# Reordering a chunked recurrence: next level's masked product in the slot of the inverse, groups ten slots apart

## The diff under test

The masked product of every level but the first moves from a beat of its own into the beat of the level before, behind that level's inv_x and inv_t (the last one takes r0 with it). The inverse has six beats instead of ten and a group 29 instead of 33. A new group begins every ten slots instead of twelve.

```diff
--- before.py
+++ after.py
@@ -64,7 +64,7 @@
 AHEAD = 3
 NSMALL = 1160
 LEVELS = (2, 4, 8, 16, 32)
-OFFSET = 12
+OFFSET = 10
 AHEAD_BEATS = 7
 UP_PIECE = 75
 GU_PIECE = 56
@@ -169,8 +169,12 @@
     for n in range(len(LEVELS)):
         last = n == len(LEVELS) - 1
         banks_a, banks_x, banks_t = (b0,), (b0,) if n else (6,), (b0,) if n == 0 or last else (6,)
-        out += [[("inv_a", g, n, banks_a)] + ([("r0", g, (6,))] if last else []),
-                ([] if last else [("inv_x", g, n, banks_x)]) + [("inv_t", g, n, banks_t)]]
+        first = [("inv_a", g, n, banks_a)] + ([("r0", g, (6,))] if last else [])
+        if n:
+            out[-1] += first
+        else:
+            out.append(first)
+        out.append(([] if last else [("inv_x", g, n, banks_x)]) + [("inv_t", g, n, banks_t)])
     out += [[("wu", g, (b0, b1))], [("mq", g, (b0, b1))], [("oo", g, ())]]
     out += [[("link", g, i, (4 + i % 2,) if i < NC - 1 else ())] for i in range(NC)]
     if g == GROUPS - 1:
```

## What the kernel has to compute

```python
def wkv7_scan(r, w, k, v, kk, a, reverse):
    def step(state, inp):
        r_t, w_t, k_t, v_t, kk_t, a_t = inp
        sa = jnp.einsum('bhij,bhj->bhi', state, -kk_t)
        state = (state * w_t[:, :, None, :] + sa[..., None] * (kk_t * a_t)[:, :, None, :]
                 + v_t[..., None] * k_t[:, :, None, :])
        return state, jnp.einsum('bhij,bhj->bhi', state, r_t)
...
y = direction(0, False) + direction(1, True)
```

## Where the time went without the edit

| what | before |
|---|---|
| median of 3 runs | 3975.27 us (3974.74 to 3975.91) |
| the profiled execution's own time | 3977.9 us |
| its span in the trace | 3976.1 us |
| TensorE busy (PE) | 3783.7 us, 95% |
| VectorE busy (DVE) | 1684.3 us, 42% |
| ScalarE busy (ACT) | 1439.1 us, 36% |
| mean granted TensorE clock | 0.984 |
| chain that ended last | PE 84%, DVE 8%, ACT 3%, issue 2% |

### One profiled run, no edit

How to read it: one execution, slowest core, us unless ns; L and a number is a source line. 1 busy time by engine, 2 the same in 40 slices (tenths; PEclk the granted TensorE clock), 3 DMA queues, 4 the chain that set the end, 5 groups by cost and what they waited for, 6 DMA issues and landing times.

```text
span 3976.1 us, 67100 instructions
## 1 busy us (share of the span) xinstructions
PE 3783.7 (95%) x28976; PEld 3059.2 (77%) x28976; DVE 1684.3 (42%) x2714; ACT 1439.1 (36%) x2442; POOL 1388.7 (35%) x581
## 2 busy tenths in 40 slices
PE   8888999999999889999999989999999999999999
PEld 7777778788887776688888776777888777787887
DVE  5554541577145554603682257414111376332112
ACT  3354252232323442523223243634222436424222
POOL 4001324434442002244444354133444443244443
PEclk9999999999999999999999999999999999999999
DMA  3001222276220002122473221112222221122222
GB/s 143 2 4 45 82 75 85 85 251 222 93 87 33 4 4 91 66 85 106 161 269 123 93 85 64 43 64 101 92 99 88 103 85 39 51 103 84 86 101 90
DMA packets 37150, 356.65 MB, mean 90 GB/s; under 512 B 4224, under 2 KB 4352, under 8 KB 17920
## 3 DMA queue, kind: packets, MB, share of 16 engines
q1 hardware_dynamic: 19584, 278.93, 18.9%
q10 hardware_dynamic: 17280, 73.48, 5.2%
HBM read 350.29 MB, written 2.10 MB: 89 GB/s over the span
## 4 chain that ended last, share of the span: by engine, by line
PE 84%; DVE 8%; ACT 3%; issue 2%; POOL 1%; DMA 1%; DVEq 0%; SPq 0%; PEldq 0%; ACTq 0%; PEld 0%; POOLq 0%
PE banks L757 23%; PE banks L759 23%; PE banks L758 22%; PE banks L1110 10%; PE banks L2151 3%; ACT arena L1471 1%; ACT arena L2304 1%; PE banks L2233 1%; POOL ring_r L855 1%; DMA ring<-stream 1%; DVE arena L1949 1%; DVE arena L2628 1%; PE banks L1217 0%; DVE arena L2627 0%; DVE arena L1843 0%
## 5 line engine op out<-in xcount | busy, mean ns | idle before, releaser
L855 POOL TENSOR_TENSOR ring_r<-ring,hi_ring 128x1024 fp32r<-128x1024 f32 x490 | 1202.4, 2458 | 2252.0 <-ACT hi_ring L846 2250.9
L757 PE MATMUL banks<-xT_r,ring_r 128*128 128x512 f32 (+1 forms) x2480 | 955.6, 385 | 25.8 <-issue 14.1
L759 PE MATMUL banks<-xT_r,hi_ring 128*128 128x512 f32 x2096 | 829.2, 396 | 0.0
L758 PE MATMUL banks<-x_lo_r,hi_ring 128*128 128x512 f32 x2096 | 825.4, 394 | 0.0
L846 ACT ACTIVATE hi_ring<-ring 128x1024 fp32r<-128x1024 f32 x490 | 511.3, 1047 | 734.0 <-DMA ring<-stream 289.2
L757 PEld LDWEIGHTS banks<-xT_r,ring_r 128*128 128x128 f32 x2480 | 472.5, 191 | 124.5 <-issue 26.7
L759 PEld LDWEIGHTS banks<-xT_r,hi_ring 128*128 128x128 f32 x2096 | 396.1, 189 | 94.1
L758 PEld LDWEIGHTS banks<-x_lo_r,hi_ring 128*128 128x128 f32 x2096 | 398.2, 190 | 90.3 <-issue 3.3
L1110 PE MATMUL banks<-arena 64*64 64x64 f32 (+4 forms) x7456 | 350.0, 246 | 53.0 <-DVE arena L1843 23.8
L1471 ACT ACTIVATE arena<-banks 128x512 f32<-128x512 f32 x366 | 214.7, 595 | 413.8 <-PE banks L759 255.2
L757 PE MATMUL banks<-hi_ring,pairs 128*128 128x512 f32 x864 | 341.8, 396 | 4.0 <-POOL ring_r L855 4.0
(11 more groups left out here) (263 smaller groups left out, 5504.1 us busy)
## 6 DMA issues: line engine op xcount, KB each, us to landing
ring<-stream SPq DMA_DIRECT2D x132, 2048.0 KB, 7.7
arena<-ada ACTq DMA_DIRECT2D x96, 512.0 KB, 4.9
arena<-ln_rows ACTq DMA_DIRECT2D x5, 1024.0 KB, 7.7
arena<-edge ACTq DMA_DIRECT2D x4, 1024.0 KB, 5.1
arena<-edge ACTq DMA_DIRECT2D x2, 1792.0 KB, 8.3
arena<-pack ACTq DMA_DIRECT2D x2, 1485.0 KB, 6.6
arena<-pack ACTq DMA_DIRECT2D x2, 1200.5 KB, 5.5
x<-x_in SPq DMA_DIRECT2D x4, 512.0 KB, 7.4
```

What stands on the lines that cost most here:

```text
L757: first = nc.tensor.matmul(out_, left[1], right[0], start=start, stop=False)
L758: low = nc.tensor.matmul(out_, left[0], right[1], start=False, stop=False)
L759: return first, low, nc.tensor.matmul(out_, left[0], right[0], start=False, stop=stop)
L855: nc.gpsimd.tensor_tensor(feed.raw(n, ring_r), feed.raw(n), feed.hi(n).bitcast(F32), ALU.subtract).then_inc(split_lo, 1)
```

## Forecast, written ahead of the run

The prediction took TensorE, in fixed program order, to set the recurrence's pace, so only its waits could change. Its terms gave +1.5 us per group, times 16 groups +24 us; it named 3996 us, range 3964 to 4014 us.

## Measured

The edit cost 0.92% of the run time.

The changed kernel took 4016.1 us, median of 5 runs (4004.3 to 4026.9), against 3975.3 us before (3974.7 to 3983.3). The ratio is 1.0092, 95% interval 1.0077 to 1.0108, so it is slower by about 37 us. Measured again later, beside the kernel before, it was 1.0092 (1.0058 to 1.0125).

The account below looks back on a forecast made before the run.

Parts of the forecast that it names:

- The ceiling on what could be won: TensorE's waits in the recurrence: at most about 3 us per group, some 45 us over 8 groups in 2 layers.
- The needless slot boundary: Masked product's slot boundary in the inverse: needless except at the first level; there wait grows 0.3 to 0.7 us per group.
- The first mask: Mask handoff in the inverse: next group's preparation no longer stands behind the first masked product, +0.45 us.
- The gram: Gram wait, 0.74 us, grows by about 0.4: the last level has one product ahead of it, the fourth had two.
- The rest of the handoffs: A preparation burst on ScalarE and the denser gram and WU slots add perhaps 0.3 us per group.
- waits for the later levels' masks: Mask handoff in the inverse keeps its boundary but loses fillers: one link falls to a level instead of two.
- The forecast's own sum: Recurrence: +1.5 us per group, times 16 groups +24 us; lead and tail of single links taken as zero.
- The way to the other side: Three groups overlapping in some slots fill mask and gram waits: up to 1.5 us per group gone, 3951 us; faster 0.24.

## Afterwards

### Why the prediction was right, and where its size fell short

**Direction and mechanism: right.** The forecast was that TensorE sets the pace in the recurrence in a fixed program order, that only its waits can change, and that they would grow. In layer 0's recurrence TensorE's busy time moved by 1.6 us and its idle time by 11.0 us (33.9 to 44.9), so that the layer took 260.1 us instead of 247.5 us. The main cause of the measured outcome is this: in the new order of TensorE's work, handoffs between TensorE and VectorE or ScalarE lost the work that stood between them. Three sites hold 9.5 of the 11.0 us. One comes from the merge itself, the copy ahead of the second level's masked product. The other two, the first level's mask and the gram's operands, come from the way ten slots line the next group up with the merged inverse: with the merge kept and the groups twelve slots apart their waits were 0.5 us and nil. The ceiling on what could be won was too low, about 3 us a group: idle time before was 33.9 us in 8 groups, 4.2 each.

**The needless slot boundary: right in the main.** The forecast was that the masked product that is moved forward waits only at the second level, 0.7 us instead of 0.3, and at the later levels for nothing, as the other product covers the copy. In the program the second level's product takes the bank that inv_t of the first level has just filled, so it waits for the last of the two copies. After the change it waited 0.72 us in every group, against 0.25 to 0.29 before (0.73 in the first). The third level's did not wait; the fourth's did, 0.16 to 0.25 us in six groups, which the forecast had at nothing. All waits for ScalarE copies together rose by 3.2 us a layer, 0.4 us a group; 0.4 had been forecast. With the second level's product alone put back into a beat of its own they fell from 8.5 to 4.5 us.

**The first mask: right in size.** The forecast was +0.45 us a group, because the next group's prep no longer stands behind the first masked product; measured +4.0 us in 8 groups, 0.5 each. With the matrix products of prep moved back there this wait fell from 4.6 to 0.5 us.

**The gram: about right.** The forecast was +0.4 us a group for the wait of the next group's gram for its prepared operands, as only one product of the last level stands ahead of it; measured +2.3 us in 8 groups, 0.3 each. With prep_b and prep_ar one beat earlier the wait vanished, and layer 0 took 255.3 us instead of 260.1.

**The rest of the handoffs: right in sum, not shown in its parts.** The forecast was 0.3 us a group for a burst of preparation on ScalarE and for denser slots; outside the three sites idle time rose by 1.5 us in 8 groups, 0.2 each, and no row ties it to either. The waits for the later levels' masks, said to lose a filler, did not grow (11.4 and 11.2 us). The total came to 11.0 us of idle time in 8 groups, 1.4 each, against 1.5.

**The size of the whole: too low.** The forecast's own sum, 24 us, gives 3999 us; it named 3996, which is 21 us above before, and gave no reason for the step down. Measured was +37 us by the ratio (1.0092, interval 1.0077 to 1.0108); that is 4011.8 us, inside the range of 3964 to 4014, while the median of the runs, 4016.1 us, is 2 us above it. The term that was missing is the granted clock: the forecast counted every wait and put no price on time at 1.2 GHz.

What this time costs shows in two traces of the changed kernel. In layer 0, 21 us more at 1.2 GHz made the recurrence 5.5 us longer (265.6 against 260.1 us): busy time rose by 7.6 us and idle time fell by 2.1, so the waits became shorter there. In layer 1, 24 us more made it 7.9 us longer (298.0 against 290.1 us). That is about 0.3 us for each us. The mean clock over the changed kernel's first five runs was 0.982, against 0.985 over 20 runs of the kernel before; that is about 28 us more at the lower level, worth some 8 us (an estimate from these figures). The waits' share is twice the 12.6 us of layer 0, where the changed kernel ran at the full clock, about 25 us. Together that is 33 us, within the interval of the ratio (31 to 43 us). The clock also explains why the profiled run's layer 1 lengthened by 23.1 us and layer 0 by 12.6: idle time rose by 9.5 and 11.0 us, but busy time by 13.6 and 1.6 us, as TensorE stood at 1.2 GHz for some 31 us of layer 1.

The Trainium skill, "TensorE: Matmul & The Clock Gate", section "HAM oscillation — how this bites in real kernels", says that idle gaps of TensorE send it back to the lower rate. The trace agrees as far as it goes: the clock of layer 1 fell after 4 us in which TensorE was busy for 2.26 us. The Trainium skill, "TensorE: Matmul & The Clock Gate", section "Terms", puts the loss at the time spent there times one half. By that figure the 21 and 24 us would cost an estimated 10 and 12 us; measured were 5.5 and 7.9 us, and the measurement decides.

**The way to the other side: half true.** The case against the forecast was that three groups in one slot fill the waits. They do: with the merge alone, at the old spacing of twelve slots, the kernel took 4089.4 us (ratio 1.0267) and idled for 70.5 us in layer 0; at ten slots it is 44.9 us. The merge alone costs far more than the whole change, and the closer spacing pays back about two thirds. The forecast came out near because it was drawn up for both parts together, slot against slot, and some of that was luck: reckoned in the same way, the merge alone was expected at 3990 to 4005 us, 84 us too low at the top of the range. That reckoning did not follow ScalarE's order, where a burst of exponentials got ahead of the copy that the next product (wu) needs. This wait, up to 2.6 us a group, holds under half of the 36.6 us of idle time that the merge alone added to layer 0; over a third more were waits for VectorE that had not been priced.

**What stays open.** With the second level's product put back and prep's products moved back, all three sites' waits fell (the gram's to nil) and 22 of the 37 us came back, some of it by a higher clock. TensorE still idled for 39.0 us in layer 0, against 33.9 before. Moving prep alone brought nothing that can be measured, as other waits rose by 4.6 us. So the sites are where the time is spent, but they are not independent: the order as a whole sets the sum. The old order of beats with the groups ten slots apart was not run, so what the closer spacing does without the merge is not known. That the waits bring on the lower clock fits the kernel with the most idle time, which had the lowest clock (0.973 to 0.978 with the merge alone). It does not fit all: with prep_b and prep_ar one beat earlier there was less idle time in layer 0 (40.7 us) than with the change and nearly the same clock (0.978 to 0.984, against 0.978 to 0.985). It was not tested by itself.

### What to carry to other kernels

When several chains are interleaved in one program order, count for each handoff what stands between producer and consumer on the engine that sets the pace, and do it slot against slot for the new alignment: fewer slots in a chain mean fewer fillers, and the spacing of the chains must be judged together with their length. Follow the helper engines' own order too, since a burst there can get ahead of the one copy that is waited for. Judge a repaired wait by the sum of all waits and by the time, since here a wait of 4.1 us a layer vanished and the kernel took 4009.3 us, which is not told apart from the change (4016.1 and, measured again, 4009.7 us).

### What the runs showed of the hardware

The start of the recurrence, where TensorE goes from dense 128x512 products to small ones with gaps, is where the clock often fell to 1.2 GHz and stayed there: 31 us in layer 1 of the changed kernel, 1276 to 1307 us, after 4 us in which TensorE was busy for 2.26. Measured again, the same kernel spent 17 us at 1.2 GHz at the start of layer 0 and 3 us at the start of layer 1. The kernel before ran that part of layer 1 at 2.4 GHz and spent 3 us at 1.2 GHz at the start of layer 0. With the merge kept and the groups twelve slots apart there were many shorter falls, some of them after its long waits, as here (TensorE alone; length, busy, instructions, clock):

```profile
222.00:226.00 4.00, 2.28 (x98) 1.00 0.04 8
226.00:230.00 4.00, 1.41 (x40) 0.82 0.00 0
230.00:234.00 4.00, 3.11 (x51) 0.75 0.00 0
```

A microsecond at 1.2 GHz cost about 0.3 us in this recurrence, as the products take longer and the waits between them shorter. The second unexpected thing is "issue", time in which nothing that the profile shows was waited for: it rose from 4.9 to 8.1 us in layer 0 when prep_b and prep_ar moved one beat earlier and the gram's wait of 7.3 us went, so that part of the gain was lost to it. What it is stays open.
